# A hybrid decoder on eight cores: the weight queue waits for the next tile of x before gate 10

**Profiler page.** The page is one execution under the profiler, slowest core; times in us unless marked ns, Lnnn a source line. Parts: engine busy times, 40 slices in busy tenths (PEclk is TensorE's granted clock), DMA queues, the critical chain, the costliest instruction groups (busy, mean ns, idle before and its releaser), DMA issues.

```text
span 1887.5 us, 37460 instructions; the slowest of 8 cores (1861.1 to 1887.5 us)
## 1 busy us (share of the span) xinstructions
PE 1679.8 (89%) x14064; PEld 1329.3 (70%) x14064; DVE 841.7 (45%) x1790; ACT 783.8 (42%) x1200; POOL 409.3 (22%) x774
## 2 busy tenths in 40 slices
PE   5587999979899799997999979999899989899996
PEld 3355777857678576885768757687677867678885
DVE  5536453336435255343563435533454335543412
ACT  2543465423643236532355324543255432544212
POOL 2111222212112121221212212122221222212221
PEclk9877999999999898998989989899898999989998
DMA  9644977999669996799858988589885898857994
GB/s 196 112 66 66 153 110 103 135 202 153 103 90 153 176 162 110 114 158 168 141 88 123 174 146 139 87 120 186 145 141 78 129 199 134 144 86 125 184 141 107
DMA packets 147247, 252.37 MB, mean 134 GB/s; under 512 B 20352, under 2 KB 37888, under 8 KB 147072
## 3 DMA queue, kind: packets, MB, share of 16 engines
q0 software_dynamic: 110880, 197.38, 70.6%
q1 hardware_dynamic: 36192, 52.60, 9.8%
HBM read 416.70 MB, written 21.69 MB: 232 GB/s over the span
## 4 chain that ended last, share of the span: by engine, by line
PE 62%; DMA 12%; SPq 8%; ACT 7%; DVE 6%; issue 4%; DVEq 0%; ACTq 0%; POOLq 0%
PE pf L92 36%; PE pm L92 25%; SPq L128 8%; DMA XB<-x 6%; DMA XB<-xT 4%; ACT L98 3%; DVE FFR L101 2%; DMA UDX<-FFR 2%; DVE NTMP L109 2%; ACT TMPF L98 1%; ACT SQM L98 1%; ACT MR L98 1%; DVE ACTB L101 1%; PE pm L95 1%; DMA WR<-w_in_u 0%
## 5 line engine op out<-in xcount | busy, mean ns | idle before, releaser
L92 PE MATMUL pf<-HF,WR 128*128 128x272 bf16 x5632 | 711.4, 287 | 65.5 <-ACT TMPF L98 65.5
L92 PEld LDWEIGHTS pf<-HF,WR 128*128 128x128 bf16 x5632 | 562.2, 101 | 198.5 <-issue 80.3
L92 PE MATMUL pf<-ACTB,WR 128*128 128x272 bf16 x2816 | 330.6, 279 | 0.0
L101 DVE TENSOR_TENSOR ACTB<-pf,TMPF 128x544 bf16<-128x544 f32 x176 | 127.1, 722 | 435.6 <-PE pf L92 312.1
L92 PEld LDWEIGHTS pf<-ACTB,WR 128*128 128x128 bf16 x2816 | 275.5, 98 | 50.6
L92 PE MATMUL pm<-H,WR 128*128 128x272 bf16 x2304 | 285.2, 282 | 17.5 <-DMA WR<-w_in_u 5.7
L92 PEld LDWEIGHTS pm<-H,WR 128*128 128x128 bf16 x2304 | 225.5, 99 | 73.8 <-issue 30.2
L98 ACT ACT_TABLE_LOAD x143 | 183.5, 1283 | 120.1 <-PE pm L92 65.9
L98 ACT ACTIVATE TMPF<-pf 128x544 f32<-128x544 f32 x176 | 109.5, 622 | 257.6 <-PE pf L92 249.3
L128 POOL DMA_DIRECT2D WR<-w_gate_u x176 | 94.8, 539 | 328.7 <-PE pf L92 254.0
L98 ACT ACTIVATE MR<-pm 128x544 f32<-128x544 f32 (+4 forms) x184 | 94.0, 524 | 173.1 <-PE pm L92 172.8
(11 more groups left out here) (116 smaller groups left out, 1358.1 us busy)
## 6 DMA issues: line engine op xcount, KB each, us to landing
WR<-w_gate_u POOLq DMA_DIRECT2D x176, 256.0 KB, 6.8
WR<-w_up_u POOLq DMA_DIRECT2D x176, 256.0 KB, 6.9
WR<-w_in_u POOLq DMA_DIRECT2D x160, 256.0 KB, 5.8
WR<-w_down_u POOLq DMA_DIRECT2D x128, 256.0 KB, 6.1
WR<-w_out_u POOLq DMA_DIRECT2D x64, 256.0 KB, 4.7
WR<-w_down_u POOLq DMA_DIRECT2D x64, 192.0 KB, 6.5
XB<-xT SPq DMA_DIRECT2D x32, 272.0 KB, 14.5
x<-FFR SPq DMA_DIRECT2D x32, 272.0 KB, 22.1
```

The costliest lines, as they stand in the source:

```text
L92: return Ins(self.h and self.h.matmul(out, lhsT=lhsT, rhs=rhs, start=start, stop=stop))
L101: return Ins(self.h and self.h.tensor_tensor(out=out, in0=in0, in1=in1, op=op))
```

**Starting point.**

- median of 3 runs: 1888.63 us (1878.65 to 1912.78)
- the profiled execution: 1889.06 us, of which its slowest core spans 1887.5
- spans of the 8 cores: 1861.1 to 1887.5 us, granted clock 0.936 to 0.942
- TensorE (PE) busy: 1679.8 us, 89%
- VectorE (DVE), ScalarE (ACT), GpSimd (POOL) busy: 45%, 42%, 22%
- packets of the weight queue q0: 197.38 MB, 70.6% of 16 DMA engines' span
- packets of SyncE's queue q1: 52.60 MB, 9.8%
- chain that ended last, by line: PE on L92 36% and 25%, SyncE's issues 8%, loads of x 6% (XB<-x) and 4% (XB<-xT)

**Task.**

```
h = rmsnorm(x, norm_mix_pre[l]);  P = h @ w_in[l]        # ten blocks, 256 wide
ya = gated short conv, yb = multi-scale pooling, yc = hgrn2 scan, yd = wide conv + layernorm
x = x + rmsnorm(concat(ya, yb, yc, yd) @ w_out[l], norm_mix_post[l])
h = rmsnorm(x, norm_ffn_pre[l])
ff = (silu(h @ w_gate[l]) * (h @ w_up[l])) @ w_down[l]
x = x + rmsnorm(ff, norm_ffn_post[l])
```

**Change tried.** In `gpsimd`, ahead of the issue of gate 10 of tile pass 1 to 6 (that is, in rounds 2 to 7), GpSimd also waits until all eight pieces of x of the round's mixer have landed. Units up to up 9 are issued as before. No instruction is moved, and TensorE, ScalarE, VectorE and SyncE have the same lists. `name[0]` is the tile pass of the FFN.

```diff
@@ -490,6 +490,9 @@
                 if slot in last:
                     pool.wait_ge(pe_done, ("used", last[slot]))
                 last[slot] = name
+                if name[1:] == ("gate", 10) and 1 <= name[0] < 2 * NTILE - 1:
+                    for k in range(8):
+                        pool.wait_ge(x_in[(name[0] + 1) % 2][k], ("x", name[0] + 1))
                 if kind == "down":
                     k0, nk = PIECES[name[3]]
                     src, w = w_down_u[l, i, :, k0 * 128:(k0 + nk) * 128], nk * 128
```

**Predicted.** Bound: late landing of x's last piece, sharing DMA engines with prefetched weights. Terms: 9.5 - 0.7 - 0.8 - 0.3 - 0.9 = 6.8 us a round, 41 us in six, 1889.06 to 1848 us; range 1826 to 1878.

**Effect.** New time over old: 0.969, so faster.

The changed kernel takes 1821.38 us (median of 4 runs, 1819.57 to 1829.63), the kernel before 1886.45 in the same comparison. The ratio is 0.969, 95% interval 0.965 to 0.974: 58 us faster by the ratio, with 50 to 67 as its interval. A second comparison on another occasion gave 0.969 (0.964 to 0.974).

What follows compares the result with a forecast made beforehand.

Steps and rivals of the forecast that it cites:

- term 1: Loads of x, from up 9's landing to piece 7: without the weights' part x lands 9.5 us earlier a round.
- term 2: TensorE at gate 9: with x earlier, gate 9 comes on the path; cost 0.3 to 2.5 us, taken 0.7.
- term 5: Last `UDX` copy, on the chain: weights now queue beside it; cost 0 to 3 us a round, taken 0.9.
- Rival D: Fresh unit lands in 4.3 us, clock stays up, later costs 0.5 us in all: 9 a round, 1835 us; chance 0.16.
- my 62%: Weights' part of the shared queue time from up 9's landing to piece 7, 64.5 / (64.5 + 39.1), expected to fall away.
- cross-check: SyncE's queue: 280 GB/s implied for x, against 266 GB/s at program start with nearly only loads of x queued.
- upper bound: Gain from x landing earlier: 10.5 us a round where x moves at somewhat over 300 GB/s.
- Term 3: Gate 10, issued only at piece 7, starts 5.5 us behind it; cost 0.8 us a round, bounds nothing to 2.0.
- Term 4: Units behind gate 10: prefetch lead gone, TensorE waits for weights 0 to 2 us a round, taken 0.3.
- Rival A: Part paid back at `UDX`: lost lead and full queue cost 5.0 us, leaving 3.0 a round, 1871 us; chance 0.25.
- Rival B: Refill behind gate 10 does not keep up: at 2.4 us a unit, 4.5 us lost a round, 1916 us; chance 0.06.
- C: SyncE's queue alone no faster than 5 us a piece of x: 2 us lost a round, 1901 us; chance 0.06.

Runs made afterwards that it cites:

- rel3: Changed kernel with GpSimd's wait at gate 10 cut to pieces 0 to 3 of x; ratio 0.996 to the kernel before.
- before_loads1st: Kernel before, no hold, SyncE issuing all eight loads of x ahead of the eight stores; ratio 0.962 to the kernel before, 0.965 in the repeat.
- rel5: Changed kernel with GpSimd's wait at gate 10 cut to pieces 0 to 5 of x; ratio 0.967 to the kernel before.
- late: Changed kernel with gate 10 held until TensorE has finished the sum of squares, instead of piece 7's landing; ratio 0.979 to the kernel before.
- loads1st: Changed kernel, hold kept, with SyncE issuing all eight loads of x ahead of the eight stores; ratio 0.968 to the kernel before.

**Why the prediction was right, and which term was off.**

The forecast was faster by 41 us, 1848 us, range 1826 to 1878. It is faster, by 58 us by the ratio and 65 by the medians. The median of 1821 lies just under the range; 1889 less 58 is 1831, inside it. The way by which x gains stood as described, but term 1 was sized too low, term 2 too low as well, term 5 did not come, and the clock had no term. Rival D's 54 us were nearest; it has the clock that stays up and terms 2 to 5 near nothing in sum.

- **What bounds it**: right. Holding the weights after up 9 shortens the chain's piece of x from 30 to 19 us, and rel3, which holds too but ends before that stretch, brings a fifth of a round's gain. That it is what stands beside and ahead of piece 7 that counts, and not the hold as such, is shown by before_loads1st.
- **Term 1, x earlier by 9.5 us: mis-sized, it is 11.6.** This is the step that failed. I took x's part of the shared stretch from its 39.1% of packet time, 6.4 us for what was left of it, and 1.0 us a piece. Alone, the queue moved 1.42 MB in 4.3 us at 92.5%, 0.78 us a piece. A packet of SyncE's queue took 110 ns in the shared stretch and 85 ns alone, so a share of packet time is not the time that the queue needs alone. (Whether the packet waits for those of the other queue or for memory that both read was not tested.) The gap between up 9's landing and piece 7's square was 4.3 us here in round 6, where I had 6.4; over all rounds it is 3.9 of 14.8. By my 62% that stretch would have given 9.2 us; it gave 10.9. The other 0.7 is that up 9 itself lands sooner behind its issue (13.1 us, 13.8 before). I had the same work in the queues until then, but gate 10, issued 1.85 us behind up 9, had been in them too, which is the likely reason. My cross-check, 266 GB/s in the program's start, was no lone queue either: GpSimd's small first loads took 12.9% of the engines' packet time in those 11 us. And the 10.5 us that I gave as the upper bound need about 350 GB/s, not somewhat over 300.
- **Term 2, gate 9 on the path: 0.7 forecast, 1.4 found.** Up 9 starts 2.5 us behind the square of piece 7 in the mean of 48 rounds, where it was 1.15. In round 6 gate 9 was late by 1.35 us; in rounds 2 and 3 it was 3.00 and 2.32.
- **Term 3, gate 10 late: 0.8 forecast, 0.8 found.** Gate 10 was to start 5.5 us behind the square and starts at 5.4. It landed 4.5 us behind its issue in round 6 (1281.70 to 1286.20), 4.7 in the mean (3.8 to 6.6), and the issue stands half a microsecond behind piece 7, which I had not counted. rel5, which does not wait for it, has the 0.8 us back, and late, which waits longer, pays 3.3 more.
- **The clock had no term.** I took gate 9 near the full clock in term 2, but priced nothing for what follows. Up 9, gate 10 and up 10 took 7.26 us, at a granted clock of 0.81; here the stretch has 1.00, and gate 10 takes 2.01 us. Before, TensorE had idled 5.53 us and 2.77 us just ahead of them, now 1.35. Over 48 rounds the granted clock from the square to gate 10's activation went from 0.77 to 0.98. Terms 2 and 3 together are 2.2 us and the stretch grew by 0.8, so some 1.4 us a round came back. Nearly all of it stands at up 9: before, 3.1 us lay between its start and gate 10's (1.15 and 4.3), where 16 multiplications at full clock take 1.85. No run isolates the clock; on the six rounds it is part of the 22 us less that TensorE is busy.
- **Term 4, the lead is gone: 0.3 forecast, nothing found in the rest of the round.** Gate 11 lands 8.6 us behind the square in the mean, where I had 8.9, but I had it 0.7 ahead of its use, and in rounds 2 and 3 TensorE waits 0.98 and 0.76 us for it. Behind gate 11 no wait for weights follows within the next 150 us but one of 0.5 us in the 48 rounds, and the rest of the round is 189.7 us against 189.6. The refill kept up through the dense 24 us, at a DMA share of 1.07.
- **Term 5, `UDX` meets a full queue: 0.9 forecast, nothing found.** TensorE waited 13.6 us for it in seven places, 16.7 before. Rival A had its whole weight here, and falls with it.
- Rival B (refill too slow) and C (x no faster alone) did not come. A mild form of B can be made: in loads1st eight stores share the queues with the refill, and TensorE waits 26.6 us for weights, though the kernel stays as fast.

**What to carry to other kernels.**

When a transfer that everything waits for shares the DMA engines with a prefetch that runs far ahead, hold the prefetch, not at the start of the transfer but from the unit whose packets would stand beside its last pieces, and let it go as soon as they have landed, or a piece or two earlier. Count what stands ahead of the awaited piece in its own queue too: taking the stores from in front of the loads brought as much as the hold, and the two do not add, since x had then landed before the weights that the hold keeps back. To size such an edit take the queue's rate from a stretch where it is alone, not from its share of a shared one.

**What the runs showed of the hardware.**

In the 16.4 us in which both queues had work they took packets in turn, 900 to 932, although the packets of the weight queue took longer (188 ns against 110); so that queue got 64.5% of the engines' packet time and the awaited one 39.1%. SyncE's queue alone moved 1.42 MB in 4.3 us, 330 GB/s, where beside the weights it had moved 1.79 MB in 16.4 us, 109 GB/s. A fresh unit of 256 KB came 4.5 us after its issue from GpSimd with four others issued behind it in 2.1 us; over 48 rounds it took 3.8 to 6.6 us.
